# At most two weight loads in flight from grain 50 on, in a decoder block on eight cores

**Profile.** How to read it: one execution, slowest core, us unless ns; L and a number is a source line. 1 busy time by engine, 2 the same in 40 slices (tenths; PEclk the granted TensorE clock), 3 DMA queues, 4 the chain that set the end, 5 groups by cost and what they waited for, 6 DMA issues and landing times.

```text
span 256.4 us, 3539 instructions; the slowest of 8 cores (253.9 to 256.4 us)
## 1 busy us (share of the span) xinstructions
PE 229.4 (89%) x1592; PEld 168.0 (66%) x1592; DVE 36.1 (14%) x97; ACT 20.4 (8%) x41; POOL 5.8 (2%) x15
## 2 busy tenths in 40 slices
PE   0059999999999999999999999979999999987791
PEld 0059999999999999899999497523333333422220
DVE  0020111110011111212111224220110111100002
ACT  2000000000000000000000220210111011000001
POOL 1001000000010000000000020000000000000000
PEclk9999999999999999999999999999888888888886
DMA  6999999999999999999999999999999999999921
GB/s 139 276 368 340 320 354 339 343 351 343 298 332 335 330 334 344 343 340 345 345 335 348 345 341 355 325 313 335 340 349 337 360 330 349 344 341 349 284 79 41
DMA packets 12707, 81.51 MB, mean 318 GB/s; under 512 B 1554, under 2 KB 2066, under 8 KB 3092
## 3 DMA queue, kind: packets, MB, share of 16 engines
q1 hardware_dynamic: 12260, 80.75, 93.0%
q10 hardware_dynamic: 432, 0.54, 0.9%
HBM read 81.02 MB, written 0.26 MB: 317 GB/s over the span
## 4 chain that ended last, share of the span: by engine, by line
PE 63%; issue 28%; DMA 6%; DVE 1%; ACTq 0%; POOLq 0%; POOL 0%; ACT 0%
PE ps L284 31%; PE ps L297 16%; PE ps L307 7%; DMA x_win<-in_x 6%; PE ps L383 3%; PE ps L366 3%; PE ps L262 1%; PE ps L427 0%; PE ps L357 0%; PE ps L396 0%; DVE xm L513 0%; DVE x_own L656 0%; PE ps L431 0%; PE ps L404 0%; POOLq L67 0%
## 5 line engine op out<-in xcount | busy, mean ns | idle before, releaser
L284 PE MATMUL ps<-xm,w_raw 128*128 128x128 f32 x704 | 82.0, 280 | 15.5 <-DVE xm L522 15.5
L284 PEld LDWEIGHTS ps<-xm,w_raw 128*128 128x128 f32 x704 | 81.3, 197 | 15.8 <-issue 13.9
L307 PE MATMUL ps<-w_raw,xm 128*64 128x512 f32 (+1 forms) x224 | 50.4, 610 | 0.8 <-DVE xm L513 0.8
L297 PE MATMUL ps<-hidden,w_raw 128*128 128x128 f32 x352 | 41.1, 277 | 0.0
L297 PEld LDWEIGHTS ps<-hidden,w_raw 128*128 128x128 f32 x352 | 39.9, 192 | 0.8 <-issue 0.8
L307 PEld LDWEIGHTS ps<-w_raw,xm 128*64 128x64 f32 x224 | 17.0, 151 | 28.5 <-issue 24.6
L340 PE MATMUL ps<-w_raw,hidden 128*64 128x512 f32 x88 | 24.7, 705 | 4.2 <-DMA w_raw<-in_stream 4.0
L340 PEld LDWEIGHTS ps<-w_raw,hidden 128*64 128x64 f32 x88 | 7.1, 154 | 19.9 <-issue 18.6
L513 DVE TENSOR_TENSOR gated<-ps,r_wide 128x256 f32<-128x256 f32 x11 | 4.7, 425 | 57.8 <-PE ps L284 57.7
L478 ACT ACTIVATE gated<-gated 128x256 f32<-128x256 f32 x11 | 4.6, 417 | 77.5 <-DVE gated L513 77.5
L513 DVE TENSOR_TENSOR h_own<-ps,gated 64x512 f32<-64x512 f32 (+1 forms) x6 | 3.9, 648 | 34.5 <-ACT gated L501 34.5
(11 more groups left out here) (67 smaller groups left out, 58.8 us busy)
## 6 DMA issues: line engine op xcount, KB each, us to landing
w_raw<-in_stream SPq DMA_DIRECT2D x75, 1024.0 KB, 33.1
w_raw<-in_stream SPq DMA_DIRECT2D x4, 256.0 KB, 27.0
x_win<-in_x ACTq DMA_DIRECT2D x2, 256.0 KB, 12.2
w_pool<-in_pool SPq DMA_DIRECT2D x1, 256.0 KB, 28.6
w_spatial<-in_spatial SPq DMA_DIRECT2D x1, 256.0 KB, 26.1
out_own<-x_gained SPq DMA_DIRECT2D x2, 128.0 KB, 1.8
counts<-in_count SPq DMA_DIRECT2D x1, 128.0 KB, 31.0
bias_bc<-in_bias SPq DMA_DIRECT2D x2, 64.0 KB, 23.8
```

The costliest lines, as they stand in the source:

```text
L284: last = nc.tensor.matmul(ps[:, GU_BANK[g % 2], cut], block_of(n, KD * side + k), xm[:, k, :], start=k == 0, stop=k == KD - 1)
L297: last = nc.tensor.matmul(ps[:, DOWN_BANK[j % 2], 0:P], block_of(n, i % BLOCKS), hidden[:, b, :], start=b == 0, stop=b == FB - 1)
L307: made = nc.tensor.matmul(ps[rows, bank, 0:width], stat, span(n, lo + e * apart, width), start=first, stop=last)
```

**Starting point.**

- time, median of 3 runs: 258.52 us (257.52 to 278.67)
- the profiled execution: 258.13 us
- its span on the slowest core (2): 256.4 us, all cores 253.9 to 256.4 us
- TensorE busy: 229.4 us (89%)
- weight queue, share of the 16 engines' span: 93.0%, 80.75 MB
- rate over the span: 318 GB/s
- granted TensorE clock, cores 2 and 3: 0.937 and 0.938; the others 0.990 to 0.999

**Task.**

```python
def block(x, ...):                      # x (1, 512, 1024) float32, D_FF = 2816
    x = x + 0.5 * swiglu(rmsnorm(x, g1), gate1, up1, down1)
    p = rmsnorm(x, g_mix) @ w_in        # 1024 -> 1536: u | v | z
    y_a = gelu(u) * (causal(w_s) @ rmsnorm_per_head(gelu(v)) + b_s)   # 8 heads, chunks of 128
    y_b = (causal_means(z, (2, 4, 8, 16)) - z) @ w_pool * scale       # 4 groups of 128 columns
    x = x + concat(y_a, y_b) @ w_out
    x = x + 0.5 * swiglu(rmsnorm(x, g2), gate2, up2, down2)
    return rmsnorm(x, g_final)

def swiglu(h, gate, up, down):
    return (silu(h @ gate) * (h @ up)) @ down
```

**Patch.** From grain 50 on (the eighth grain of the second FFN's gate and up) the issue of grain n has one more wait: the semaphore of grain n - 2 has to show that it has landed in full. The expression for a grain's semaphore and value moves into a helper, `loaded`, which TensorE uses as well. Nothing else is changed: ring, order, sizes and products stay. Grain 75 waits once, ahead of its four pieces.

```diff
+
+PACED, AHEAD = 50, 2
...
+        def loaded(n):
+
+            return w_loaded[n % RING], 16 * sum(m % RING == n % RING and m not in PIECED for m in range(n + 1))
+
...
             def load(n, pieces=range(PIECES)):
                 if n >= RING:
                     sp.wait_ge(w_used, n - RING + 1)
+                if n >= PACED:
+                    sp.wait_ge(*loaded(n - AHEAD))
                 if n not in PIECED:
                     sp.dma_start(w_raw[:, n % RING, :], stream[n]).then_inc(w_loaded[n % RING], 16)
                     return
...
                 elif i == 0:
-                    pe.wait_ge(w_loaded[n % RING],
-                               16 * sum(m % RING == n % RING and m not in PIECED for m in range(n + 1)))
+                    pe.wait_ge(*loaded(n))
```

**Forecast.** The prediction took the weight stream to bound the kernel up to its last microseconds. It summed 258.5 us before, plus 1.3 for idling engines, minus 0.5 for finishing together, to about 259.3 us, range 257.0 to 265.5.

**Effect.** Run time went up by 4.5%.

The changed kernel took 269.85 us (median of 7, 268.38 to 284.48) against 258.52 us of the kernel before: a ratio of 1.0451 with a 95% interval of 1.042 to 1.0481, slower. In three of the seven runs before and two of the seven after, the cores of one die ran at a lower granted clock and the time was 278.67 to 284.48 us; the ratio leaves these runs out. In the profiled execution (268.79 us) the spans of the eight cores lie between 265.0 and 267.1 us.

The account below looks back on a forecast made before the run.

Parts of the forecast that it names:

- The weight stream bounds the end, and nothing is left to absorb a slower one: From 230 us on TensorE waits for grains, 4.0 us in all; what grains 50 to 75 lose, the end loses.
- An issue on an idle queue costs at most 1.8 us, so the slowest engine always finds work, and the engines ahead of it idle for 0 to 0.1 us a grain: Grains 50 to 75: issue costs at most 1.8 us, about 3.0 us stay queued; idling totals 0 to 2.6 us.
- The fast engines' freedom to run ahead is what is lost: From grain 50 on, engines kept together cannot run ahead and may idle a little, 0 to 2.6 us in all.
- Up to 1.5 us comes back because the engines finish together: At the last grain, the sixteen engines finish together instead of some microseconds apart, giving back up to 1.5 us.
- The strongest way to the other side that was named: Grains 50 to 75 wait for slowest parts: 0.3 us each, 7.8 us, 266.3 us; slower by over 2%, chance 0.19.

**Why the prediction was wrong.**

**The main cause.** With two loads in flight the core's 16 DMA engines run short at every refill: some have nothing to do before the next load's packets come, and the packets that start then take longer. From grain 50 on each grain took 3.52 us from landing to landing instead of 3.11 us (core 4), 0.42 us more over 24 grains, 10.0 of the 11.6 us by which the last weights landed later. With three loads in flight instead of two, and nothing else changed, the kernel took 258.14 us, as before (ratio 1.001); with one it took 310.48 us. The slow part of each period lies behind the refill: in the changed kernel 8 KB packets that start 1.25 to 3.0 us after a full landing took 436 to 493 ns on average (range over the eight cores), those of the first 1.25 us 363 to 396 ns. With three loads in flight no such difference is left (384 to 395 and 377 to 397 ns).

**"The weight stream bounds the end, and nothing is left to absorb a slower one": right.** On core 4 the last weights landed 11.6 us later and the span grew by 11.9 us, from 255.2 to 267.1 us; from the last landing to the end it was 7.2 to 8.2 us on every core of both kernels. TensorE's clock is no rival: in the changed kernel core 0, at a mean granted clock of 0.989, took 265.0 us, and core 4, at 0.931, 267.1 us.

**"An issue on an idle queue costs at most 1.8 us, so the slowest engine always finds work, and the engines ahead of it idle for 0 to 0.1 us a grain": this is the step that failed.** The 1.8 us came from a 128 KB store at the end of the kernel and were set against 3.0 us of queued transfer. A 1 MB load with an empty queue measured 1.0 us to its first packet, 1.6 us to the first packet of the sixteenth engine, a first packet of 0.75 us where the others take 0.31 to 0.35 us, and 0.33 us from the last packet to the full semaphore. That is some 2.4 us in all, on top of the transfer. The sixteen engines' parts of a grain also landed 1.2 us apart (median), and the issue waits for the last. 2.4 and 1.2 us together are more than the 3.0 us that one queued grain covers, as an estimate from these numbers. It can be more: at the issue of grain 50, the first that had to wait, with few engines still at work on the grains before (two to eight of the 16), the new load's first packet came 0.9 to 1.0 us after the issue on four cores and 2.0 to 2.3 us after it on the other four. The sum charged 0.05 us a grain; 0.42 us was measured. The sum also had no term for slower packets.

**"The fast engines' freedom to run ahead is what is lost": only in part.** They do idle more than was allowed. At 172 to 215 us, on core 4, 15.0 engines had a packet under way in the changed kernel instead of 16.0, and packets took 410 ns on average instead of 386 ns. The product of the two ratios is 0.88, and 298 of 337 GB/s is 0.88. There the idle engines are one half of the loss; in the median of the eight cores 4% fewer engines are at work and a packet takes 9% longer, so the longer packets are the greater part. But the lead itself was worth little: with three loads in flight the engines' parts of a grain landed 2.0 to 2.9 us apart, where it was 4.2 to 8.2 us before, at no cost. The run with one load in flight shows a packet that takes longer, the first one after a pause; that this is also what lengthens the packets with two in flight fits their place in the period, but is not shown engine by engine, as the records do not name the engine of a packet.

**"Up to 1.5 us comes back because the engines finish together": wrong.** The spread did fall, from 7.3 to 1.2 us, but the last grain took 3.74 us from grain 74's landing to its own, where it took 2.58 us. Its four pieces now wait for grain 73, and a lead of the fast engines that is taken away does not make the slowest faster.

**What the hole at 162 to 168 us was worth.** Around its first wait the changed kernel moved 107 GB/s for 6 us, where the kernel before moved 318, which makes 1.3 MB less. This most striking mark of the profile is not where the time went. With the wait ahead of grain 50 alone, and all later loads issued freely, the kernel took 258.98 us (ratio 1.0056, interval 1.0031 to 1.008). In the changed kernel grain 50 still landed only 0.4 us later than before.

**The strongest way to the other side that was named,** every grain waiting for its slowest part with the latency of issue showing, at 0.3 us a grain and 266.3 us, is in the main what happened, at 0.42 us a grain. Slower packets, a large part of the measured loss, were not in it. It had too small a chance, since a latency measured on a 128 KB store was used as an upper bound for a 1 MB load, and the stated range ended at 265.5 us, below this way's own figure.

**What stays open.** How the 0.42 us divide between the wait for the slowest of the sixteen and the fixed part of a load; pacing by the first of the sixteen increments instead of the last was not tried. Open too are why the packets behind a refill take longer, and why a load's first packet came after 1 us on some cores and after 2 us on others. The two attempts with half-size loads, each half paced by itself, brought costs of their own: with 4 KB packets the kernel took 274.62 us, with halves of 64 partitions 301.81 us. The first shows only that with 1.5 grains queued at each issue the engines idle less (15.7 of 16 at work in the median of the eight cores, against 15.4).

**What to carry to other kernels.**

A limit on loads in flight is free only while the loads already queued at an issue cover what a load needs besides its transfer, and the spread of the 16 engines. Here that was 2.4 + 1.2 = 3.6 us by the measured parts. One queued grain, 3.1 us, did not cover it and the stream lost 12% of its rate; two, 6.2 us, did. Holding all loads in flight against the whole latency of a lone load is too kind: 2 x 3.1 = 6.2 us is more than 4.9 + 1.2 = 6.1 us, and two loads were still too few. The latency measured under the limit says nothing new either: with two in flight it averages 6.95 us, twice the period, as each landing releases an issue. Measure the parts on loads of the same size, not on a small store. In a stream that bounds the kernel read the distance of full landings, not the GB/s of one slice: a hole that only eats the fast engines' lead cost 1.4 us, the loss of 12% in the rate, without any hole, 10 us. Do not split loads to refill more finely without pricing the smaller packets.

**What the runs showed of the hardware.**

- One 1 MB load with nothing else in the queue: 4.9 us from issue to full landing, of which 1.0 us to the first packet. With another load's slowest parts still under way, 0.9 to 2.3 us to the first packet. The Trainium skill, "DMA: Bandwidth & Descriptors", section "Latency and other measured facts", has about 0.6 us to the first byte on this kind of queue. The trace has 1.0 us to the first packet of a load of this size, and the measured figure is the one that counts here.
- The first 8 KB packet of an engine after a pause took 0.75 us, the later ones 0.31 to 0.35 us. With three loads in flight the packets that start behind a landing are no longer than the others (384 to 395 ns against 377 to 397).
- Packets of 4 KB took 197 to 216 ns on average with a long queue, those of 8 KB 380 to 386 ns (ranges over eight cores, two chips), and the rate was 300 to 332 GB/s against 337 to 344. The medians are 159 and 309 ns: half of the packets are as fast for their size in either form, and the mean is raised by a tail of long packets.
- Loads to 64 of the 128 partitions ran at 218 to 225 GB/s with all engines busy.
- In the kernel before, with its long queue, the 16 engines land their parts of one grain 4.2 to 8.2 us apart (medians of the eight cores). With the queue emptied once at grain 50 it was 1.3 to 2.6 us, at nearly the same time, so the drift costs almost nothing.
